# Conformer, latent attention and expert retrieval on eight cores: a new split of the low halves, a later convolution, ten whole-slot panels

**Trace summary.** How to read it: one execution, slowest core, us unless ns; L and a number is a source line. 1 busy time by engine, 2 the same in 40 slices (tenths; PEclk the granted TensorE clock), 3 DMA queues, 4 the chain that set the end, 5 groups by cost and what they waited for, 6 DMA issues and landing times.

```text
span 762.3 us, 9150 instructions; the slowest of 8 cores (754.8 to 762.3 us)
## 1 busy us (share of the span) xinstructions
PE 668.1 (88%) x3316; PEld 542.0 (71%) x3316; DVE 647.7 (85%) x964; ACT 486.2 (64%) x603; POOL 193.5 (25%) x82
## 2 busy tenths in 40 slices
PE   4997295388999888997769999999999999999995
PEld 4996283367988665765547888888877777777774
DVE  2759969976438798999999999999979999999996
ACT  3435744274376469556367888888856677777774
POOL 2283799042006677867000000000000000000000
PEclk9999788698999989999899999999999999999999
DMA  8996947030006779989579999999999999999992
GB/s 248 320 333 216 322 145 217 1 110 1 1 1 221 242 261 288 274 300 307 182 242 291 326 305 295 296 299 297 290 267 336 340 343 342 328 335 342 338 330 91
DMA packets 28637, 191.04 MB, mean 251 GB/s; under 512 B 3336, under 2 KB 3592, under 8 KB 6960
## 3 DMA queue, kind: packets, MB, share of 16 engines
q1 hardware_dynamic: 28592, 190.45, 77.8%
HBM read 189.92 MB, written 0.52 MB: 250 GB/s over the span
## 4 chain that ended last, share of the span: by engine, by line
PE 47%; DVE 29%; DMA 10%; ACT 5%; POOL 4%; issue 3%; SPq 1%; DVEq 0%; ACTq 0%
PE ps L539 12%; PE ps L534 11%; PE ps L535 11%; DVE rest_part L419 8%; DMA ring<-vtab 8%; DVE conv L1263 7%; PE ps L837 4%; DMA wkv<-wkv 3%; POOL xall_lo L1174 3%; PE ps L574 2%; PE ps L566 2%; PE ps L567 2%; PE ps L568 2%; ACT hi_part L911 2%; DVE cand L1472 2%
## 5 line engine op out<-in xcount | busy, mean ns | idle before, releaser
L911 ACT ACTIVATE hi_part<-ring 128x1024 fp32r<-128x1024 f32 x302 | 302.8, 1056 | 91.8 <-DMA ring<-vtab 58.0
L419 DVE TENSOR_TENSOR rest_part<-ring,hi_part 128x1024 fp32r<-128x1024 f32 x252 | 328.1, 1350 | 26.0 <-ACT hi_part L911 24.6
L419 POOL TENSOR_TENSOR rest_part<-ring,hi_part 128x1024 fp32r<-128x1024 f32 x50 | 132.6, 2683 | 89.2 <-ACT hi_part L911 89.2
L534 PE MATMUL ps<-hi_part,x_hi 128*128 128x512 f32 x268 | 109.5, 409 | 0.1
L534 PE MATMUL ps<-hi_part,a_hi 128*128 128x512 f32 x256 | 104.2, 407 | 2.2 <-ACT hi_part L911 2.2
L535 PE MATMUL ps<-hi_part,x_lo 128*128 128x512 f32 x268 | 105.3, 393 | 0.0
L539 PE MATMUL ps<-rest_part,x_hi 128*128 128x512 f32 x268 | 85.3, 400 | 19.7 <-DVE rest_part L419 18.1
L535 PE MATMUL ps<-hi_part,a_lo 128*128 128x512 f32 x256 | 100.5, 392 | 0.0
L1263 DVE SCALAR_TENSOR_TENSOR conv<-u,vec,conv 128x128 f32<-128x128 f32 x240 | 88.4, 443 | 0.0
L539 PE MATMUL ps<-rest_part,a_hi 128*128 128x512 f32 x256 | 83.0, 405 | 0.3
L539 PEld LDWEIGHTS ps<-rest_part,x_hi 128*128 128x128 f32 x268 | 49.6, 190 | 35.7 <-DVE rest_part L419 22.4
(11 more groups left out here) (252 smaller groups left out, 1042.9 us busy)
## 6 DMA issues: line engine op xcount, KB each, us to landing
ring<-utab SPq DMA_DIRECT2D x64, 1024.0 KB, 7.5
ring<-vtab SPq DMA_DIRECT2D x64, 1024.0 KB, 11.1
ring<-wfront SPq DMA_DIRECT2D x35, 1024.0 KB, 7.9
xall<-xall SPq DMA_DIRECT2D x8, 512.0 KB, 21.8
xtok<-xtok SPq DMA_DIRECT2D x8, 512.0 KB, 8.5
wkv<-wkv SPq DMA_DIRECT2D x1, 1280.0 KB, 20.7
ring<-wfront SPq DMA_DIRECT2D x2, 512.0 KB, 9.0
wq<-wq SPq DMA_DIRECT2D x1, 1024.0 KB, 19.4
```

The source lines that it names most:

```text
L419: eng.tensor_tensor(rest_part[place], ring[place], hi_place(q), ALU.subtract).then_inc(S["lo_" + lo_engine(q)], 1)
L534: mm(to, x_h, hi[:, k, :], start=first, stop=False)
L911: fn(hi_place(q), ring[:, s % RING, q % 2], ACT.Copy).then_inc(S["hi_ready"], 1)
```

**Starting point.**

| | us |
|---|---|
| median of 3 runs (763.45 to 774.29) | 764.0 |
| the profiled execution, its time | 764.2 |
| its span (slowest core; others from 754.8) | 762.3 |
| TensorE busy | 668.1 (88%) |
| VectorE busy | 647.7 (85%) |
| ScalarE busy | 486.2 (64%) |
| GpSimd busy | 193.5 (25%) |
| HBM read, mean rate | 189.92 MB, 250 GB/s |

**Task.**

```python
n = rms_norm(x) ; z = n @ w_in           # GLU a | GLU b | q latent | kv latent | rotary key | gate c | gate m
u = a * sigmoid(b)
y = causal depthwise conv(u, 31 taps) + dw_b
y_conv = silu(layer_norm(y)) @ w_pw      # 1024 x 1024
q = rms_norm(q_c) @ w_q_up ; kv = rms_norm(c_kv) @ w_kv_up
k, q get a rotary part ; 8 heads, block-causal softmax ; y_mla = o @ w_o
merged = sigmoid(gate_c) * y_conv + sigmoid(gate_m) * y_mla
h = x + merged @ w_out
# retrieval: q = rms(h) @ w_q ; per head two top-16 of 128 keys, sums of the 16 x 16 pairs, top-16 of 256
act = gelu(rms(h) @ u_tab.T) * weights   # here for all 16384 experts, weights zero outside the picks
out = rms_norm(h + act @ v_tab) * g
```

**Modification.**

- The key/value projections are copied out of PSUM unscaled; the token norm goes into the rotary table (on GpSimd) and into the scale of the latent rows. The squares of the tokens move behind the projection. `kv` uses seven banks in place of five.
- `xall_lo` (eight subtractions of 128x1024) and `wkv_lo` move from GpSimd to VectorE, in between parts of the convolution.
- The channels of pairs 2 and 3 are convolved later: pair 2 around the rotation of the queries and the first two heads, pair 3 in heads 1 to 4. The layer norm follows in heads 5 and 7.
- The attention output is projected before the convolution's.
- `HALF_SPLIT` goes from 5 to 10 panels; GpSimd takes the low halves of the split slots of panels 0 to 5, VectorE those from panel 6 on.
- The second operand of the pair sums `cand` is read from a copy in PSUM.

```diff
-LAST_CUT = 22
+CUT_EARLY = 12
+CUT_LATER = 20
...
-HALF_SPLIT = 5
-POOL_FIRST = 4
+HALF_SPLIT = 10
+POOL_PANELS = 6
+KV_BANKS = 7
...
 def lo_engine(q):
-    if q < 2 * S_CONVOUT or 2 * S_U <= q < 2 * S_U + 4 * HALF_SPLIT + POOL_FIRST:
+    if q < 2 * S_GATE + 16 or 2 * S_U <= q < 2 * S_U + 4 * POOL_PANELS:
         return "pool"
...
 # ScalarE, the reader of kv
-            fn(turn[:, t % 2, :], ps[:, b, 0:LORA], ACT.Square, scale=col(C_KRS + t), accum_out=col(C_KSS + t))
-            read_out(fn(kvs[:, t, :], ps[:, b, 0:KV], ACT.Copy, scale=col(C_KRS + t)), "kv", t)
+            fn(turn[:, t % 2, :], ps[:, b, 0:LORA], ACT.Square, accum_out=col(C_KSS + t))
+            read_out(fn(kvs[:, t, :], ps[:, b, 0:KV], ACT.Copy), "kv", t)
+            if t >= 2:
+                squares(t, t + 1)
...
 # GpSimd, the rotated keys
+                pool.wait_ge(S["krstd_ready"], 1)
+                tt(rope_all[:], rope_all[:], col(C_KRS, KT).unsqueeze(1).unsqueeze(3).to_broadcast([P, 2, KT, RH]),
+                   ALU.mult).then_inc(S["krot_step"], 1)
...
 # VectorE, up to the rotated queries
+        def token_rests(first, end):
+            for t in range(first, end):
+                v.wait_ge(S["xall_hi_ready"], t + 1)
+                dv.tensor_tensor(xall_lo[:, t], xall[:, t], xall_hi[:, t % 3], ALU.subtract).then_inc(S["xall_lo_ready"], 1)
...
+        for t in range(4, KT):
+            token_rests(t, t + 1)
+            convolve(1, 4 * t - 12, 4 * t - 8)
...
-        convolve(2, 4 * TAPS // 5)
-
+        convolve(1, 20)
...
-        convolve(3, 0, LAST_CUT)
+        convolve(2, 0, CUT_EARLY)
...
         dv.tensor_tensor(halves(qrot)[1], t1, t2, ALU.add).then_inc(S["qrot_ready"], 1)
-        convolve(3, LAST_CUT)
+        convolve(2, CUT_EARLY, CUT_LATER)
...
 # VectorE, in the heads
         row_max(0)
+        convolve(2, CUT_LATER, CUT_LATER + 5)
         divide(0)
         row_max(1)
...
+        convolve(2, CUT_LATER + 5)
...
+            if h < LN_MEAN:
+                convolve(3, 8 * h - 8, min(8 * h, TAPS))
...
 # VectorE, the key search
-                b1, b2 = (best[:, 2 * h - 2 + k, :] for k in range(2))
+                b1, b2 = best[:, 2 * h - 2, :], second_best(h - 1)
...
-        for p in range(HALF_SPLIT - 1, PANELS):
+        for p in range(POOL_PANELS - 1, PANELS):
```

More of the change, by code:

```diff
@@ L47 @@
 S_GATE = S_GLU + KC
-S_CONVOUT = S_GATE + 8
-S_MLAOUT = S_CONVOUT + 4
-S_OUT = S_MLAOUT + 4
+S_MLAOUT = S_GATE + 8
+S_CONVOUT = S_MLAOUT + 4
+S_OUT = S_CONVOUT + 4
 S_ROUTER = S_OUT + 4
@@ L74 @@
 G_PAIR = 2
+LN_MEAN, LN_VAR = 5, 7
 def jobs():
@@ L90, in jobs @@
     for t in range(KT):
-        job(("kv", t), [1 + t % 5], "act")
+        job(("kv", t), [1 + t % KV_BANKS], "act")
     job(("cqT",), [0], "act")
@@ L115, in jobs @@
     scores(1)
-    job(("lnvar",), [7], "dve")
     for h in range(HEADS):
+        if h == LN_MEAN:
+            job(("lnmean",), [6], "dve")
+        if h == LN_VAR:
+            job(("lnvar",), [7], "dve")
         if h == 7:
@@ L129, in jobs @@
         job(("vup", g), [g], "dve")
+    job(("mlaout", 0), [4], "dve", S_MLAOUT + 1)
+    job(("mlaout", 1), [5], "dve", S_MLAOUT + 3)
+    job(("convout", 0), [2], "dve", S_CONVOUT + 1)
+    job(("mT", 0), [6], "dve")
     job(("convout", 1), [3], "dve", S_CONVOUT + 3)
-    job(("mlaout", 0), [4], "dve", S_MLAOUT + 1)
-    job(("mT", 0), [6], "dve")
-    job(("mlaout", 1), [5], "dve", S_MLAOUT + 3)
     job(("mT", 1), [7], "dve")
@@ L178, in hi_places @@
     places, before, users = {}, {}, {}
-    late = SPLIT_INDEX[2 * S_MLAOUT]
+    late = SPLIT_INDEX[2 * S_CONVOUT]
     late -= late % HI_RING
@@ L440, in slot @@
                 sp.wait_ge(S["used"], 2 * (s - RING + 1))
-            src = d["wfront"][s] if s < S_U else d["utab"][s - S_U] if s < S_V else d["vtab"][s - S_V]
+            front = s + 4 if S_MLAOUT <= s < S_MLAOUT + 4 else s - 4 if S_CONVOUT <= s < S_CONVOUT + 4 else s
+            src = d["wfront"][front] if s < S_U else d["utab"][s - S_U] if s < S_V else d["vtab"][s - S_V]
             load(ring[:, s % RING].rearrange("p a b -> p (a b)"), src, S["slot_in"][s % RING])
@@ L475, in _ @@
         tokens(5, KT)
+        slot(KC)
         token_rows(3, KT)
-        slot(KC)
         slot(KC + 1)
@@ L493, in _ @@
         wait_job(sp, "kv", KT - 1)
+        sp.wait_ge(S["xsq_ready"], KT)
         load(wkT[:], d["wkT"], S["wkT_in"])
@@ L617, in _ @@
             for c in range(KC):
-                last = three(ps[:, 1 + t % 5, 0:KV], xall_hi[:, t % 3, c, :], xall_lo[:, t, c, :], wkv_hi[:, c, :], wkv_lo[:, c, :],
+                last = three(ps[:, 1 + t % KV_BANKS, 0:KV], xall_hi[:, t % 3, c, :], xall_lo[:, t, c, :], wkv_hi[:, c, :], wkv_lo[:, c, :],
                              c == 0, c == KC - 1)
@@ L701, in _ @@
         scores(1)
-        wait_banks(pe, "lnvar")
-        pe.wait_ge(S["lnsum_ready"], 2)
-        done(mm(ps[:, 7, 0:P], ones, lnsum[:, 1, :], start=True, stop=True))
         for h in range(HEADS):
+            if h == LN_MEAN:
+                wait_banks(pe, "lnmean")
+                pe.wait_ge(S["lnsum_ready"], 1)
+                done(mm(ps[:, 6, 0:P], ones, lnsum[:, 0, :], start=True, stop=True))
+            if h == LN_VAR:
+                wait_banks(pe, "lnvar")
+                pe.wait_ge(S["lnsum_ready"], 2)
+                done(mm(ps[:, 7, 0:P], ones, lnsum[:, 1, :], start=True, stop=True))
             if h == 7:
@@ L748, in _ @@
         split_panel(S_MLAOUT, oT_hi, oT_lo, 4)
+        wait_banks(pe, "mlaout", 1)
+        split_panel(S_MLAOUT + 2, oT_hi, oT_lo, 5)
         def merged_turned(g):
@@ L760, in residual_turned @@
             turned(2 + g, [h_own[:, c * P:(c + 1) * P] for c in range(4 * g, 4 * g + 4)])
-        wait_banks(pe, "mlaout", 1)
-        split_chunks(S_MLAOUT + 2, oT_hi, oT_lo, 0, 5)
+        wait_banks(pe, "convout", 0)
+        pe.wait_ge(S["y_lo_ready"], 1)
+        split_panel(S_CONVOUT, y_hi, y_lo, 2)
+        wait_banks(pe, "convout", 1)
+        split_chunks(S_CONVOUT + 2, y_hi, y_lo, 0, 3)
         merged_turned(0)
-        split_chunks(S_MLAOUT + 3, oT_hi, oT_lo, 4, 5)
+        split_chunks(S_CONVOUT + 3, y_hi, y_lo, 4, 3)
         wait_read(pe, "mT", 0)
@@ L857, in _, with root @@
         fn = nc.scalar.activation
-        def root(var_sem, count, out_sem, ap):
+        def root(var_sem, count, out_sem, ap, src=None):
             sc.wait_ge(S[var_sem], count)
-            fn(ap, ap, ACT.Sqrt).then_inc(S[out_sem], 1)
+            fn(ap, ap if src is None else src, ACT.Sqrt).then_inc(S[out_sem], 1)
         for n in range(2):
@@ L885, in round_tokens @@
             fn(xall_hi[:, t % 3], xall[:, t], ACT.Copy).then_inc(S["xall_hi_ready"], 1)
-        sigmoids(0, 2)
+        sigmoids(0, 3)
         sc.wait_ge(S["wkv_in"], 16)
@@ L892, in _ @@
         ins.then_inc(S["wkv_gain_ready"], 1)
+        sigmoids(3, 4)
         sc.wait_ge(S["wkv_gain_ready"], 1)
         fn(wkv_hi[:], wkv[:], ACT.Copy).then_inc(S["wkv_hi_ready"], 1)
-        sigmoids(2, 3)
+        sigmoids(4, 5)
         round_tokens(0)
+        sigmoids(5, 6)
         round_tokens(1)
-        sigmoids(3, 5)
+        sigmoids(6, KC)
         round_tokens(2)
[L900 to L903, removed]
         def round_piece(q):
@@ L951, in _ @@
                 fn(flat(row_pick[:]), flat(gate_row[:]), ACT.Copy).then_inc(S["bias_hi_ready"], 1)
+        root("kvar_ready", 1, "krstd_ready", col(C_KRS, KT), col(C_KV, KT))
+        root("kvvar_ready", 1, "kvrstd_ready", col(C_KSS, KT))
+        round_piece(2 * S_GATE + 3)
         wait_job(sc, "cqT")
@@ L1030, in _ @@
                ACT.Copy).then_inc(S["hi_parts"], 1)
-            if h == 5:
-                sc.wait_ge(S["ln_ready"], 1)
-                silu(0, KC // 2)
+            if h == LN_MEAN:
+                sc.wait_ge(S["centred"], 1)
+                fn(flat(lnsq[:]), flat(conv[:]), ACT.Square).then_inc(S["lnsq_ready"], 1)
             if h + 2 < HEADS:
                 softmax(h + 2)
[L1036 to L1039, removed]
             if h % 2:
@@ L1044, in _ @@
                                 scale=vec[:, V_KG + m:V_KG + m + 1]), "attend", h // 2, m)
-            if h == 5:
-                sc.wait_ge(S["silu_ready"], 2)
-                fn(y_hi[:], conv[:], ACT.Copy).then_inc(S["y_hi_ready"], 1)
+        round_piece(2 * S_MLAOUT + 4)
+        sc.wait_ge(S["ln_ready"], 1)
+        silu(0, KC // 2)
         for g in range(2):
@@ L1050, in _ @@
             fn(flat(oT_hi[:, 4 * g:4 * g + 4, :]), ps[:, g, :], ACT.Copy).then_inc(S["hi_parts"], 1)
+        silu(KC // 2, KC)
+        sc.wait_ge(S["silu_ready"], 2)
+        fn(y_hi[:], conv[:], ACT.Copy).then_inc(S["y_hi_ready"], 1)
         def merged_rounded(g):
@@ L1126, in _ @@
                 key_scores(3)
-            if p == SEL_PANEL - 3:
+            if p == POOL_PANELS:
                 sc.wait_ge(S["shifted_ready"], 1)
@@ L1168, in gated @@
```

(88 more changed lines are left out.)

91 lines of the change are left out of this document (29 added, 62 removed).

**After the run.** Change in run time: -2.3%.

The changed kernel takes 745.93 us (median of 4 runs, 744.23 to 748.4) against 763.73 us before: a ratio of 0.9768, 95% interval 0.9743 to 0.9794, or 18 us less. The forecast was 728 us, with 745 as its upper bound. A ratio compares only the executions without a slowed group of cores, so it is not the quotient of the two medians beside it. The profiled execution took 748.4 us, the span of its slowest core (core 0) is 746.6 us.

The account below looks back on a forecast made before the run. Two stretches were taken as bound by VectorE and GpSimd while TensorE waits: ahead of attention and in the u panels. 764 - 28 (front) + 5 (heads) - 13 (panels) = 728 us, range 713 to 745.

Parts of the forecast that it names:

- the front: Stages ahead of attention: 28 of TensorE's 41.1 us of waiting for token rests, scaled projections and rotated queries would be gained.
- heads and output projections: Attention heads and the projections after them: moved convolution taps and an unfilled last head were charged 5 us.
- the panels: u panels: about 17 of 18.5 us of waiting gained, less 4 us for whole slots, net 13 us.
- VectorE's added token rests: Ahead of the rotated queries: VectorE still makes these first, so only 28 of 41.1 us were counted as gained.
- taps in front of a division: In the heads: a tap run before a division or row maximum delays a head; part of the 5 us charge.
- a last head that nothing fills: Last head: the convolution's output projection no longer fills it; part of the 5 us charge.
- whole slots: u panels: five more slots multiplied whole at 3.6 us each, replacing somewhat shorter split ones; charged 4 us together.
- The v steps: Behind the u panels: they follow the table's stream and keep their length, so both gains reach the end.
- The strongest way to the other side: Heads each delayed 4 us, output projection 9: the whole 41 us eaten, about 762 us less the panels' gain, or 765.

**Why the prediction was wrong.**

The forecast was 728 us: 764, less 28 for the stages ahead of attention (the front), plus 5 for heads and output projections, less 13 for the panels. Measured were 745.9 us. The main cause: on core 7, which is compared in the traces of both kernels, the first head starts 18.7 us earlier, and all of it is lost again before the panels, so that nearly only the panels' gain is left. With the front of the change alone the kernel kept 0.9958 of its time (0.9909 to 1.0007), and with the panel part alone 0.9731 (0.9606 to 0.9856), as the whole change (0.9768). On core 7 the front came out 9.3 us short of the forecast, heads and output projections 13.9 us dearer, the panels 4.5 us better: 18.7 us together, where the forecast missed the time by 17.9.

**Front: the waits went as forecast, the start did not follow.** Before, TensorE waited 41.1 us ahead of attention, and I counted 28 of them as gained. The waits for the token rests (12.0 us) and for the scaled copy (8.0 us) went, and that for the rotated queries fell from 21.1 to 13.8 us: 27.3 us in all. What I put at nothing is what stands behind a wait that is taken away. Ahead of the queries TensorE now waits 4.8 us for GpSimd's low halves of the gate weights, 2.7 us for a rounded row of the gate bias and 0.6 us for a high half, 8.1 us that were not there before, and the queries are transposed 19.9 us earlier. Ahead of the first head the wait for its probabilities then grew from 5.0 to 7.2 us.

That 13.8 us of the wait for the queries are left has a reason that I did not name. I had put it down to VectorE's added token rests; what stands there is taps of the convolution at almost five times their price. VectorE on core 7 after, just before and just behind the rotation of the queries (start, us, count of the merged instructions):

```profile
94.10 26.38 DVE L1251 SCALAR_TENSOR_TENSOR conv<-u,vec,conv 128x128 f32<-128x128 f32 x21
...
125.11 3.23 DVE L1251 SCALAR_TENSOR_TENSOR conv<-u,vec,conv 128x128 f32<-128x128 f32 x12
```

and GpSimd in that time:

```profile
94.93 12.04 POOL L424 TENSOR_TENSOR rest_part<-ring,hi_part 128x1024 fp32r<-128x1024 f32 x5 [1.94 <-ACT hi_part L915]
...
113.12 9.55 POOL L424 TENSOR_TENSOR rest_part<-ring,hi_part 128x1024 fp32r<-128x1024 f32 x4 [0.37 <-ACT hi_part L915]
```

A tap takes 26.38 / 21 = 1.26 us while GpSimd works and 3.23 / 12 = 0.27 us when it doesn't. The 24 tap instructions that are still ahead of the queries so take 29 us (93.6 to 122.8), not 24 x 0.27 = 6.5. The same happens once more ahead of head 0: ten tap instructions from 145.66 us take 9.12 us beside a GpSimd run of 9.50 us.
The Trainium skill, page "SBUF — State Buffer", section "SBUF: two separate sides", says that VectorE with two SBUF inputs and GpSimd share a pair of ports that only one of them has at a time, for a whole instruction, whichever starts first. The trace agrees, with 1.26 against 0.27 us, and with the pair sums that go from up to 2.59 to 0.40 us once an operand is in PSUM.

What this price costs the kernel is argued and not shown, as no run changed it. On cores 1 and 6 of the same execution the race goes the other way. VectorE and GpSimd on core 1:

```profile
90.96 5.87 DVE L1251 SCALAR_TENSOR_TENSOR conv<-u,vec,conv 128x128 f32<-128x128 f32 x22
91.80 16.50 POOL L424 TENSOR_TENSOR rest_part<-ring,hi_part 128x1024 fp32r<-128x1024 f32 x5 [1.94 <-ACT hi_part L915]
```

The same taps take 0.27 us each there and the queries are never late, but GpSimd's five subtractions take 16.50 us and not 12.04. TensorE waits 10.2 us for them in place of 4.8, and then 7.2 us for another low half. The first head starts at 150.2 us on core 1 and at 154.1 us on core 6, against 153.5 to 157.6 us on the other six: whichever engine loses the race, TensorE waits for it.

**Heads and what follows: the step that failed.** I charged 5 us for the moved taps and for the later output projection of the convolution; it cost 18.9 us on core 7, 7.3 in the heads and 11.6 behind the last one. I had named both ways in which it would cost, taps in front of a division and a last head that nothing fills, and priced them too low. I had read that TensorE was busy 49 of 50 us and VectorE 27 there, and took VectorE's free time as room. It was free in pieces, and the pieces are not alike. VectorE on core 7 before, in two heads (an idle time stands in brackets, with what ended it):

```profile
187.06 1.22 DVE L1365 TENSOR_REDUCE stat<-ps 128x1 f32<-128x1024 f32 x1 [0.41 <-PE ps L568]
189.56 0.16 DVE L1370 RECIPROCAL stat<-stat 128x1 f32<-128x1 f32 x1 [1.28 <-ACT probs L1007]
...
194.75 1.23 DVE L1312 TENSOR_TENSOR probsT_lo<-ps,probsT_hi 128x1024 fp32r<-128x1024 f32 x1 [4.25 <-ACT probsT_hi L1029]
```

and after, with TensorE's wait behind it:

```profile
185.08 4.28 DVE L1251 SCALAR_TENSOR_TENSOR conv<-u,vec,conv 128x128 f32<-128x128 f32 x16
...
191.41 0.39 PE L573 MATMUL ps<-probsT_hi,c_hi 128*128 128x256 f32 x1 [2.46 <-DVE probsT_lo L1320]
```

Between a row maximum and the division VectorE was idle for 1.3 us, in which ScalarE made the exponentials, and eight tap steps, 16 instructions of 0.27 us (4.28 us), were put there: the division and the low half behind it come 3 us late. The idle times of 4.2 us stood in every second head and elsewhere, behind the division. No run tried the taps in those. Three parts:

- The taps of pair 3 in heads 1 to 4: two waits of 2.5 us each, 4.9 us. With these taps left out, head 0 to head 7 took 57.6 us instead of 65.7 (58.4 before). On core 7 the 7.3 us are these 4.9 us and 3.0 us more of TensorE's busy time (60.77 against 57.77 us), less 0.6 us that it stood idle before.
- The panel of the convolution's projection no longer fills the time in which the last head's probabilities are halved: a wait of 4.7 us. Taking that filling away from the kernel before cost 7 us (ratio 1.0089, 1.0062 to 1.0115). In the changed kernel ScalarE also spends 1.6 us of this time on a table load and the square root of the layer norm, which now comes that late:

```profile
222.61 1.28 ACT L867 ACT_TABLE_LOAD   x1
223.90 0.31 ACT L867 ACTIVATE own_rs<-own_rs 128x128 f32<-128x128 f32 x1
```

- The rest, some 5 us, is in the changed order of the output projections. Over the whole stretch on core 7 TensorE's waits went from 2.9 to 10.8 us: the 4.7 us, 2.7 us for the low half of the attention output, 3.2 us (2.6 before) for the merged rows. Its same 184 matmuls took 37.8 us at a granted clock of 0.86, and 33.9 us at 0.95 before. Moving ScalarE's silu out of the way gained nothing (48.6 us for the stretch, as in the change), as one wait less uncovers the next; which single change would win it back stays open.

A wait can cost more than itself. Behind the wait of 2.5 us that ends at 170.2 us the granted clock was 0.50, which is 1.2 of 2.4 GHz, up to 174 us, and the 48 matmuls of the first attention product took 8.70 us where they took 5.92 us before. Behind the 4.7 us it was 0.50 again (226.4 to 230.8 us). The other wait of 2.5 us, which ends at 191.4 us, cost only itself: the clock stayed at 1.00. The Trainium skill, page "TensorE: Matmul & The Clock Gate", section "What's actually happening", has the clock fall to 1.2 GHz when TensorE has idled and come back when it is busy; the first two waits agree with that, and the third is one without the fall.

**Panels: right in kind, better than forecast.** I gave them 13 us: 17 of TensorE's 18.5 us of waiting, less 4 for whole slots. On core 7 the panels became 17.5 us shorter (228.2 to 210.7), and the wait for VectorE's low halves went from 18.5 to 2.7 us. Core by core the gain is 13.9 to 18.2 us, 16.4 in the mean. A whole slot takes the 3.6 us that I took (36.0 us of TensorE for ten), but the 4 us that I charged for five of them cannot be seen: TensorE's busy time in this stretch went from 210.8 to 209.7 us. What cancels them is not shown. GpSimd has the split slots of panels 0 to 5 in both kernels; the five more whole slots take eight low halves from VectorE and two from GpSimd. With the pair sums back in SBUF the stretch is 215.0 to 217.8 us at full clock: the sums bring 5.2 us in the mean, the whole slots with their fewer low halves the larger part.

**The v steps** took 208.6 to 213.3 us before and 206.7 to 209.8 us after; I had them unchanged. None of the runs separates this from the spread of the cores.

The strongest way to the other side that I named was 4 us of delay in each of the eight heads and 9 us for a late output projection, 41 us together. The mechanism was the right one: waits in the heads and a late output projection. They cost 18.9 us, nearer to half of those 41 than to the 5 that I charged. By my own terms that way gives 764 - 28 + 41 - 13 = 764 us, and not the 762 less the panels' 13 that I wrote.

**What to carry to other kernels.**

Before work is moved into an engine's idle time, look at the pieces of that time and at what waits behind them: 27 us busy of 50 is no room for pieces of 4.3 us in gaps of 1.3 us, though gaps of 4.2 us lie a few instructions on, and a job that fills another engine's latency has a value of its own (7 us here) that shows only when it is moved. When a wait is taken away, ask which engine is the next to be late: 27.3 us of waits went here, and 8.1 us of new ones stood behind them. Price a VectorE instruction with two SBUF operands by the row in which GpSimd runs beside it, expect either of the two to be the slow one, and give it a PSUM operand where that is cheap. Follow a gain stage by stage: a stage that starts 19 us earlier proves nothing until the stage that sets the end starts earlier too.

**What the runs showed of the hardware that was not expected.**

- A 128x128 multiply-add of VectorE with two SBUF operands takes 0.27 us alone and 1.26 us on average beside a row of GpSimd subtractions of 2.4 us each. On two other cores of the same execution 22 of them ran through at 0.27 us each and five GpSimd subtractions took 16.50 us in place of 12.04. In both cases VectorE had begun 0.8 us before GpSimd, and what decides between the two is not shown.
- An addition over 128x256 takes 0.40 to 0.42 us with one operand in PSUM, and 0.41 to 2.59 us with both in SBUF, depending on where in GpSimd's instruction it falls. The eight sums so differ from core to core (9.3 us on core 4 before, 13.1 on core 7), and with them the panel stretch (224.5 and 228.2 us).
- Of two waits of 2.5 us in the heads one was followed by a granted clock of 0.50 for some 4 us and the other by 1.00. A wait of 4.7 us was followed by 0.50 as well.
- How much of a lower clock shows depends on how long TensorE waits in the stretch. With the panel part alone, where it hardly waits, two cores at a mean clock of 0.94 took 221.5 us for the panels against 210.6 at 1.00, 5% more. With the pair sums in SBUF four cores at 0.92 took 224 us against 215. With the front alone two cores at 0.92 took 226 us, as the six at 0.98 to 1.00 did (224.3 to 227.5): TensorE's wait for VectorE's low halves was 13.8 us on core 4 at full clock and 5.6 us on core 7 at 0.92, so the slower matmuls used up waiting time.
